# The first ring refills of a mixture-of-experts layer, taken in pieces and halves

## The edit

Fills 10 and 11 of the first job are each cut into four pieces of 512 KB, the first four fills of the second job into halves of 1 MB. TensorE raises a new semaphore `s_rel` five times: three times in the first quarter, when both experts' matmuls on the first, second and third 4 KB of each partition of slots 0 and 1 are done, and once halfway through the second and the third quarter. The pieces and first halves wait on its counts, the last piece and the second halves on `spent` as before. The pieces of both experts are issued in turn. New semaphores tell TensorE of the landed first pieces and halves; the last ones raise `landed`.

```diff
+            def row_piece(m, k):
+
+                s = slot_of(0, m)
+                if k == 3:
+                    sp.wait_ge(spent[s], fills_before(0, 0, m))
+                else:
+                    sp.wait_ge(s_rel, k + 1)
+                sp.dma_start(slot(s).rearrange("p (k n) -> p k n", k=4)[:, k, :],
+                             dn_v[m % 2, 1, :, k, :]).then_inc(landed[s] if k == 3 else s_rows, 16)
+
+            def early_half(q, a, half):
+
+                s = slot_of(1, 2 * q + a)
+                if half:
+                    sp.wait_ge(spent[s], fills_before(0, 1, 2 * q + a))
+                else:
+                    sp.wait_ge(s_rel, 4 + q)
+                sp.dma_start(slot(s).rearrange("p (k n) -> p k n", k=2)[:, half, :],
+                             gu_v[2 + a, q, :, half, :]).then_inc(landed[s] if half else s_early[q], 16)
...
-            for m in range(RING, JOB_FILLS):
-                expert_fill(0, 0, m, 0)
-            for p in range(1, CYCLE):
+            for k in range(4):
+                for m in range(RING, JOB_FILLS):
+                    row_piece(m, k)
+            for q in range(2):
+                for half in range(2):
+                    for a in range(2):
+                        early_half(q, a, half)
+            for m in range(4, JOB_FILLS):
+                expert_fill(0, 1, m, 1)
+            for p in range(2, CYCLE):
                 job(0, p, p)
...
+                        if p == 1 and q < 2:
+                            pe.wait_ge(s_early[q], 32)
                         w = tiles(i, p, (2 * q, 2 * q + 1), 2)
...
                             if kk == 1 and b == 3:
                                 ins.then_inc(spent[slot_of(p, 2 * q + a)], 1)
+                            elif first and a == 1 and ((q == 0 and b % 2 == 1) or (q in (1, 2) and kk == 0 and b == 3)):
+                                ins.then_inc(s_rel, 1)
...
+                    if first and q == 1:
+                        pe.wait_ge(s_rows, 16 * 6)
```

More of the change, by code:

```diff
@@ L228, in layer_kernel @@
         s_bias, s_half = sem("expert_biases_loaded"), [sem(f"last_halves_landed{q}") for q in range(2)]
+        s_rel, s_rows = sem("first_job_rows_read"), sem("first_down_rows_landed")
+        s_early = [sem(f"second_job_halves_landed{q}") for q in range(2)]
         s_out = sem("stored")
```

## The computation

```python
for e in range(N_EXPERTS):
    gu = ht @ w_gate_up[e] + b_gate_up[e]              # 1024 x 2048 weights
    gate = jnp.minimum(gu[:, :D_EXPERT], SWIGLU_LIMIT)
    up = jnp.clip(gu[:, D_EXPERT:], -SWIGLU_LIMIT, SWIGLU_LIMIT)
    act = (up + 1.0) * (gate * jax.nn.sigmoid(SWIGLU_ALPHA * gate))
    y = y + combine[:, e:e + 1] * (act @ w_down[e] + b_down[e])   # 1024 x 1024 weights
```

## Where the time went without the edit

| what | value |
|---|---|
| time, median of 3 runs | 1284.18 us (1284.13 to 1284.59) |
| the profiled execution's own time | 1283.76 us |
| its span | 1282.0 us |
| TensorE matmul busy | 1216.9 us (95%) |
| VectorE busy | 344.6 us (27%) |
| ScalarE busy | 158.1 us (12%) |
| moved by DMA | 445.73 MB, mean 348 GB/s |
| share of the DMA in the chain that ended last | 33% |

### One profiled run, no edit

One profiled execution on the slowest core, in us unless ns is written; L12 is line 12 of the kernel. 1 busy time (PEld: TensorE's weight loads), 2 busy tenths in 40 slices (PEclk: granted clock), 3 DMA queues, 4 the chain that ended last, 5 costly groups with the idle time before them and its releaser, 6 DMA issues.

```text
span 1282.0 us, 13854 instructions
## 1 busy us (share of the span) xinstructions
PE 1216.9 (95%) x5738; PEld 590.8 (46%) x5738; DVE 344.6 (27%) x669; ACT 158.1 (12%) x296; POOL 41.6 (3%) x73
## 2 busy tenths in 40 slices
PE   8999999999999999999999999999999999999998
PEld 7687796468444343343333334333433333343422
DVE  2647653402132213122130303020211203031202
ACT  3353321013111000010000000000100000000001
POOL 4100220000000000000000000000000000000000
PEclk9999999999999999999999999999999999999999
DMA  8634410282879999999999999999999999999996
GB/s 259 226 103 144 148 67 1 88 318 93 366 308 427 429 427 427 427 428 427 427 428 427 427 427 429 426 428 428 426 428 428 426 429 426 428 427 427 429 420 251
DMA packets 56955, 445.73 MB, mean 348 GB/s; under 512 B 12504, under 2 KB 12536, under 8 KB 31416
## 3 DMA queue, kind: packets, MB, share of 16 engines
q1 hardware_dynamic: 53848, 444.69, 83.9%
q10 hardware_dynamic: 3040, 0.08, 0.1%
HBM read 443.69 MB, written 1.07 MB: 347 GB/s over the span
## 4 chain that ended last, share of the span: by engine, by line
PE 62%; DMA 33%; SPq 2%; DVE 1%; issue 1%; ACT 1%; POOL 0%; DVEq 0%; POOLq 0%; ACTq 0%
DMA ring<-in_w_down_dram 21%; PE ps L2054 16%; PE ps L2009 12%; PE ps L1443 9%; DMA kvx<-in_w_down_dram 6%; PE ps L1948 4%; PE ps L1450 4%; DMA kvx<-in_w_gate_up_dram 3%; DMA work<-in_w_down_dram 3%; PE ps L1677 2%; PE ps L1750 2%; SPq L471 2%; PE ps L1955 1%; PE ps L1531 1%; PE ps L2019 1%
## 5 line engine op out<-in xcount | busy, mean ns | idle before, releaser
L2009 PE MATMUL ps<-ring,work 128*64 128x512 f32 x1248 | 282.1, 607 | 18.9 <-DMA ring<-in_w_gate_up_dram 18.8
L2009 PEld LDWEIGHTS ps<-ring,work 128*64 128x64 f32 x1248 | 92.2, 140 | 205.6 <-issue 195.6
L1360 DVE TENSOR_TENSOR xs<-xs,ps 128x512 f32<-128x512 f32 x64 | 44.0, 688 | 400.0 <-PE ps L1955 400.0
L2054 PE MATMUL ps<-ring,work 128*64 128x512 f32 x608 | 136.8, 596 | 6.7 <-DMA ring<-in_w_down_dram 5.0
L2009 PE MATMUL ps<-early,work 128*64 128x512 f32 x208 | 95.1, 611 | 8.0 <-DMA kvx<-in_w_gate_up_dram 7.9
L2009 PE MATMUL ps<-kvx,work 128*64 128x512 f32 x208 | 95.2, 612 | 0.0
L2009 PE MATMUL ps<-rowsT,work 128*64 128x512 f32 x192 | 86.4, 604 | 7.6 <-DMA work<-in_w_gate_up_dram 7.6
L909 ACT ACTIVATE work<-ps 128x512 f32<-128x512 f32 x32 | 19.1, 597 | 570.3 <-DVE ps L1373 570.3
L1443 PE MATMUL ps<-rowsT,ring 128*128 128x256 f32 x384 | 84.4, 380 | 3.2 <-DVE rowsT L977 3.2
L2009 PE MATMUL ps<-work 128*64 128x512 f32 x192 | 86.6, 604 | 0.0
L2054 PEld LDWEIGHTS ps<-ring,work 128*64 128x64 f32 x608 | 42.6, 137 | 81.2 <-issue 73.5
(11 more groups left out here) (314 smaller groups left out, 1209.3 us busy)
## 6 DMA issues: line engine op xcount, KB each, us to landing
ring<-in_w_gate_up_dram SPq DMA_DIRECT2D x78, 2048.0 KB, 36.1
ring<-in_w_down_dram SPq DMA_DIRECT2D x36, 2048.0 KB, 35.7
early<-in_w_gate_up_dram SPq DMA_DIRECT2D x12, 2048.0 KB, 35.2
kvx<-in_w_gate_up_dram SPq DMA_DIRECT2D x12, 2048.0 KB, 39.6
rowsT<-in_w_gate_up_dram SPq DMA_DIRECT2D x12, 2048.0 KB, 35.1
work<-in_w_gate_up_dram SPq DMA_DIRECT2D x12, 2048.0 KB, 39.5
ring<-in_w_in_dram SPq DMA_DIRECT2D x7, 2048.0 KB, 9.7
work<-in_w_down_dram SPq DMA_DIRECT2D x6, 2048.0 KB, 39.4
```

What stands on the lines that cost most here:

```text
L1360: V.tensor_tensor(dst, dst, ps[banks[tb]][:, :], ALU.add).then_inc(j_add, 1)
L2009: ins = M.matmul(ps[b][r, :], hgT[:, k, r], w[a][:, kk, WIDE * b:WIDE * b + WIDE], start=False, stop=(k == KD - 1))
L2054: ins = M.matmul(ps[4 + b][r, :], actT[:, k, r], w[a][:, kk, WIDE * b:WIDE * b + WIDE], start=False, stop=(k == KF - 1))
```

## Forecast, written ahead of the run

From the first ring refill on, the DMA weight stream was taken to bound the kernel: 5.3 - 0.8 - 0.2 = 4.3 us, so 1284.18 - 4.3 = 1279.9 us, 8 times in 10 between 1278.8 and 1281.5.

## Timing with the edit

Run time stayed within half a per cent, down by 0.19%.

| | before | after |
|---|---|---|
| time, median of 14 runs each | 1284.16 us (1283.17 to 1285.10) | 1281.43 us (1280.21 to 1283.59) |
| ratio to before | | 0.9981 (95%: 0.9974 to 0.9988) |
| the profiled execution's own time, its span | 1283.76, 1282.0 us | 1282.27, 1280.6 us |

The kernel is 2.7 us faster (1284.16 - 1281.43), where 4.3 us were forecast. The after kernel also scatters more, over 3.4 us against 1.9.

What follows compares the result with a forecast made beforehand.

Steps and rivals of the forecast that it cites:

- the first term: At the ring's refill gap, 365 to 370 us: first piece released at about 364.4 instead of 369.74, 5.3 us sooner.
- a fixed 2.3 us before the data flows: Behind the issue of the two down fills: about 2.3 us pass before data flows, so full flow begins near 366.8.
- The term for later releases: At the pairs issued at 403.52 and 414.31 us: TensorE's unmoved releases take back about 0.8 us of the lead.
- a cost of 0.2 us: At the second job's first fills: cutting them into halves may cost 0.2 us more.
- The rival for a slower end: 4 KB lines and ten extra transfers cost the stream more than the gap gives: about 1285.5 us; slower by over 0.2%: 0.03.

Runs made afterwards that it cites:

- run 418: Not a label: 418 is GB/s from 378 to 382 us, in the changed kernel with all cuts kept but none released early; measured 1285.48 us.

## Afterwards

### Why the forecast of the gain was too large

**What was right.** The forecast took the weight stream as what ends the kernel, so that a microsecond won by it is a microsecond of time. The changed kernel's stream was 1.11 MB or 2.6 us ahead at 1200 us, and the median fell by 2.7 us. With the down fills in halves the stream was 3.3 us ahead and the time 3.9 us less than that of the kernel before. This holds to about a microsecond and no better: with one transfer for both experts' pieces it was 2.9 us ahead and 1.9 us less, with the pieces alone 0.1 and 1.0. In the profiles with the down fills in halves and with all cuts released late, TensorE didn't wait for a transfer at the end: its clock was granted at 1.2 GHz for about 7 us, from 1219 us on and from 1224 us on. Such drops may be part of the difference, which wasn't tried. The issue of the first piece was also placed rightly: forecast at 364.4 us, and at 364.36 us in the profile with the joint transfers, whose clock stayed at full (365.06 us in the changed kernel, see below). The stream didn't run dry between the pieces.

**The step that failed: the first term, 5.3 us.** The forecast let 5.3 us at the issue be 5.3 us in the stream, because a pair of 512 KB pieces was to take 2.45 us, which is 1 MB at the 426 GB/s of the later stream. The main cause of the smaller gain is that the pieces don't run at that rate. They are in lines of 4 KB, and such lines start slowly after an idle gap. The forecast read the slow start as a fixed 2.3 us before the data flows, the same for any cut. But data flowed within a microsecond, at less than the full rate, and how much less depends on the lines: in the kernel before, which issued at 369.74 us, 229 GB/s moved already from 370 to 371 us. In the first 5.67 us after the first issue, the changed kernel moved 1.34 MB, and three other kernels with 4 KB lines moved 1.20 to 1.27 MB; lines of 8 and 16 KB moved 1.71 and 1.67 MB, half a megabyte or 1.1 us more. The issue came 4.7 us sooner and the stream 2.6 us: 2.1 us were lost on the way. With all cuts kept but none released early, the kernel took 1285.48 us, 1.2 us over the kernel before, at a stream 1.5 us behind beyond its later first issue. With the down fills in halves of 8 KB lines, released later than the pieces, it took 1280.32 us and lost 0.1 us on the way (3.4 us at the issue, 3.3 in the stream). With one transfer of 1 MB for both experts' pieces, still in 4 KB lines, it took 1282.47 us and lost 2.5 us on the way (5.4 and 2.9), so it isn't the number of transfers. Of the 2.1 us that the changed kernel lost, 1.5 stand in the run with nothing released early; the other 0.6 us fit a dip from 378 to 382 us, where the changed kernel carried 361 GB/s and that run 418. What made the dip stays open.

**How much of it is there without the gap.** With 36 fills in 512 KB pieces of 4 KB lines in midstream, the rate was 409 GB/s against 427, and 75.5 MB cost 8.1 us more. At that rate the two down fills would lose 0.4 us. Whether the lines or the smaller transfers cost that wasn't told apart. The rest belongs to the start and the dip; why short lines start so slowly wasn't tried, and stays open.

**The issue itself, 4.7 us and not 5.3.** In the profiled execution TensorE's clock was granted at 1.2 GHz instead of 2.4 for a stretch just before the first release: 0.50 from 360 to 362 us and 0.64 from 362 to 364. Rows of the kernel before, then of the changed kernel (window, its length, busy us of TensorE's matmuls and weight loads, VectorE, ScalarE and GpSimd, granted clock, DMA share, GB/s):

```profile
358.00:360.00 2.00, 1.18 (x12) 0.52 (x4) 1.13 (x8) 0.93 (x3) 0.00 (x0) 1.00 1.10 438
360.00:362.00 2.00, 1.33 (x12) 1.36 (x13) 0.65 (x4) 0.81 (x1) 0.00 (x0) 1.00 0.88 377
...
360.00:362.00 2.00, 2.00 (x11) 2.00 (x11) 0.42 (x1) 0.00 (x0) 0.00 (x0) 0.50 0.97 418
362.00:364.00 2.00, 2.00 (x11) 1.00 (x10) 1.00 (x5) 0.00 (x0) 0.00 (x0) 0.64 0.76 320
```

Before that TensorE had been partly idle (1.00 us busy from 354 to 356, 1.10 from 358 to 360). The same work had the same waits in the kernel before, 1.1 us later (0.61, 0.40, 0.59 and 0.90 us before its matmuls, against 0.61, 0.40, 0.59 and 0.89), and there the clock stayed at 1.00. The matmuls that gather the rows took 3.3 us instead of 2.0, and those of the first quarter 7.38 instead of 7.09. So 1.1 us that this execution was ahead before (the fill ahead of the pieces was issued at 355.87 us, before at 357.00) turned into a delay of 0.5 us for the releases of whole slots (403.98 against 403.52). The same drop, 0.66 from 360 to 365 us, stands in the profiles of both kernels that cut later fills and are the kernel before up to this point, and in two of the other four (all released late, and the pieces alone); so the change isn't needed for it. It may be part of the scatter of the times, which wasn't tried.

**The term for later releases, 0.8 us, wasn't needed.** The forecast let TensorE's releases at 403.52 and 414.31 us take back part of the lead. The DMA share was 1.01 from 370 to 400 us and from 400 to 600 us, and the lead was 1.00 MB at 395 us, 1.07 at 440 and 1.11 at 1200, so nothing was taken back there. The slower pieces had put the stream later by more than those 0.8 us, which is why the releases could come in time; this is argued, not tried.

**The halves were under-rated.** They were booked as a cost of 0.2 us. They are what carries the lead over the next wait: with the pieces alone, the stream ran dry at 378 to 382 us (121 and 172 GB/s), its lead fell from 1.19 MB to nothing, and the kernel took 1283.37 us, 1.0 us under before instead of 2.7.

**The rival for a slower end** (short lines and more transfers cost more than the gap gives) named a cost that is there, by the lines and, at the start, not by the number of transfers. But the gap was worth more: 4.7 us were won at the issue and 2.1 us paid.

### What to carry to other kernels

Where a stream of transfers sets the end, filling a gap in it pays, and the bytes moved up to a fixed moment say where the lead was won and where it was lost; here they agreed with the medians to about 1 us. When a transfer is cut to release it sooner, count what the shorter lines cost: here two halves in 8 KB lines, released later, kept 3.3 us of lead and four pieces in 4 KB lines 2.6, and the halves' median was 1.1 us lower, with intervals that overlap a little. And look at the next wait behind the gap, since without an early release there too the gap only moves.

### What the runs showed of the hardware

- A DMA share of 1.0 says nothing of the rate: at 1.00 to 1.03 the engines carried 427 GB/s in 16 KB lines, 409 in midstream in 512 KB transfers of 4 KB lines, 240 to 369 in 4 KB lines behind an idle gap, and 213 in transfers over 32 partitions.
- The first microseconds behind an idle gap carry less than the full rate at each line length tried: with 16 KB lines too only 1.67 MB moved in the 5.67 us after the issue, where 427 GB/s would carry 2.4 MB. In part the DMA engines were not busy then: from 371 to 372 us their share was 0.48.
- The tail of the stream isn't sharp. In the kernel after the share falls to 0.64 from 1260 to 1264 us and 0.38 from 1264 to 1268, so the last landing comes well behind the bulk.
